# RWKV-7 recurrence of a hybrid diffusion trunk: strict products and decays moved ahead, rest products of group 0 moved into its own turn

## The chip, the cores and the metric
One core of one Trainium2 chip. The metric is the device time of one launch in microseconds (us), median of several runs. TensorE (PE) does the matrix products, VectorE (DVE), ScalarE (ACT) and GpSimd (POOL) the elementwise work, SyncE (SP) issues the transfers of this stage. Each engine runs its own queue in program order and waits only on semaphores.

## The reference
A trunk of two layers (DEPTH = 2) over 256 context and 256 latent tokens of width 1024: gated feed-forward half steps around a token mixer. The mixer of layer 0 is half a Hyena long convolution and half a two-directional RWKV-7 recurrence of 8 heads of 64:

```python
def rwkv7_scan(r, decay, k, v, kk, a, s0, reverse):
    def step(S, inp):
        r_t, w_t, k_t, v_t, kk_t, a_t = inp
        sa = jnp.einsum('bhvk,bhk->bhv', S, -kk_t)
        S = (S * w_t[:, :, None, :] + sa[..., None] * (kk_t * a_t)[:, :, None, :]
             + v_t[..., None] * k_t[:, :, None, :])
        return S, jnp.einsum('bhvk,bhk->bhv', S, r_t)
```
It runs over the context from a zero state, then over the latents from the context's final state, forward and backward. Layer 1 mixes with gated linear attention. All in float32.

## The kernel before
The recurrence is computed in chunks of 128 tokens: chunk index j = 0..3, in each chunk two halves hf of the heads, so 8 groups gi = 2j + hf. A group holds 4 heads in both directions d, 8 squares of 128x128. Per group:

- **Strict products** (`strict`, L1442): one product per square, of decayed keys `bk0` and receptions `ar`. DVE copies them under a mask into a home (`take_strict`, L2113). They are the matrix N of a triangular system.
- **Lane work**: SP stores the strict squares to `strict_kept` in DRAM (L612), loads the 16x16 diagonal blocks of both groups of a chunk back, one block to a partition (L616), DVE inverts them there (`lane_pairs`, `lane_level`, `lanes_out`, L2196 to L2245), SP stores them (L623) and loads them as squares into `tus` (`take_back`, L598, semaphores tu_in0 for even and tu_in1 for odd groups). This is done once per chunk, for its two groups together.
- **Doubling**: three levels, 4 to 6, widen the inverse from 16 to 128: products on PE (`widen_z`, L1559), copy by ACT (`z_out`), products (`widen`, L1574), masked copies by DVE (`double`, L2153).
- **Rest products** (`rest(gi, 0..2)`, L1460): the other three kinds of squares, each copied under a mask by DVE (`take_rest`, L2142); each waits for the copies of the one before it, as they share banks 6 and 7. **turn_keys** (L1488) transposes the keys of a chunk on PE, ACT copies them out (`keys_out`).
- **Right side, solve, outputs** (L1507, L1524, L1533) of the group before, run inside the turn of group gi; DVE adds them into state and result (`take_outputs`, L2178). The right side of gi-1 needs all three rests of gi-1.
- **Decays** (`decays_of(j, d)`, L906): 4 or 5 exponentials of ACT per direction, from which POOL makes `ar` and `bk0` of chunk j (`recurrence_slots`, L2454 to L2511) for the strict products.

The order is written out by hand for each engine. On PE before the loop: strict(0), strict(1), rest(0, 0..2), both turn_keys of chunk 0. Then the turn of group gi (L1600 to L1633): widen_z 4, right_side(gi-1), widen 4, solve(gi-1), widen_z 5, outputs(gi-1), widen 5, rest 0, widen_z 6, [even: strict(gi+2), turn_keys], rest 1, [even: strict(gi+3), turn_keys], widen 6, rest 2. DVE follows in the same order (L2248 to L2284), with `lane_pairs` and `lane_level(4)` of the next chunk ahead of `double(gi, 4)` in odd groups, and `lane_level(8)`, `lanes_out` behind `take_solution`. Strict products of both halves of chunks 1 to 3 use banks 2 and 3, so strict(gi+3) waits for the copy of strict(gi+2).

Of the kernel before, what the change touches and what calls it, by code (L numbers as in the profile page):

```python
# [23 lines left out]
P = 128  # L24
# [3 lines left out]
NT = 2 * SEG  # L28
# [59 lines left out]
LANE_LEVELS = 4  # L88
# [91 lines left out]
def program(nc, A, K, out):  # L180
    chunks, piece0, arrival, holder = plan()
    with ExitStack() as ctx:
# [158 lines left out]
        def strict_home(gi):  # L341

            return arena[:, 9216:10240] if gi % 2 == 0 else h[:, gi // 2 % 2 * 1024:(gi // 2 % 2 + 1) * 1024]

        def strict_of(gi):

            return strict_home(gi).rearrange("p (d h t) -> p d h t", d=2, h=4)
# [105 lines left out]

        def chunk_of(d, j):

            return j if d == 0 else j ^ 1
# [53 lines left out]
        def _(sp):  # L510
# [89 lines left out]
            def inverse_blocks():  # L600
# [8 lines left out]
                for j in range(4):  # L609
                    for gi in (2 * j, 2 * j + 1):  # L610
                        sp.wait_ge(S("a_done"), 2 * gi + 2)
                        sp.dma_start(square_rows(strict_kept, 8 * (gi % 2), 8),  # L612
                                     strict_home(gi).rearrange("p (q t) -> p q t", t=P)).then_inc(S("lane_moves"), 16)
                    sp.wait_ge(S("lane_moves"), 128 * j + 32)
# [4 lines left out]
                    for hf in range(2):  # L619
# [6 lines left out]
                        sp.wait_ge(S("lane_moves"), 128 * j + 96 + 32 * hf)  # L626
                        if 2 * j + hf < 7:
                            take_back(2 * j + hf)

# [53 lines left out]
        def _(act):  # L683
# [158 lines left out]
            def even_mixer():  # L842
# [123 lines left out]
                keys_out(0, 1)  # L966
                keys_out(0, 0)
                for gi in range(8):
                    j, hf = gi // 2, gi % 2
                    z_out(gi, 4)  # L970
                    if gi:
                        right_side_out(gi - 1)
                    z_out(gi, 5)
                    if hf == 0 and j < 3:
                        decays_of(j + 1, 0, 0, 5)
                        decays_of(j + 1, 1, 0, 5)
# [5 lines left out]
                    if hf == 0 and gi:  # L982
# [136 lines left out]
        def _(pe):  # L1119
# [207 lines left out]
            def even_mixer():  # L1327
# [114 lines left out]
                def strict(gi):  # L1442
# [5 lines left out]
                    elif hf == 0:  # L1448
                        pe.wait_ge(S("slots_a"), 4 * j)
                        pe.wait_ge(S("slots_b"), 4 * j - 2)  # L1450
                    else:
                        pe.wait_ge(S("a_done"), 2 * gi)
                    for d in range(2):
                        for cc in range(2):
                            for e, hp in enumerate(half_rows):
                                ins = mm(bank[(0 if j == 0 else 2) + e][:, (2 * d + cc) * P:(2 * d + cc + 1) * P],
# [102 lines left out]
                def widen_z(gi, lv):  # L1559
                    tu, ns = tus[gi % 2], strict_of(gi)  # L1560
                    if lv == LANE_LEVELS:
# [3 lines left out]
                        if gi < 2 or gi % 2:  # L1565
                            pe.wait_ge(S("bkt"), 4 * (gi // 2) + 4)
                    for d in range(2):
# [996 lines left out]
```

## Time and profile before

| | us |
|---|---|
| median of 3 runs | 2260.12 (2259.29 to 2265.28) |
| the profiled execution | 2261.72 |
| its span, first to last instruction | 2259.9 |
| TensorE busy in it | 2110.5 (93%) |
| VectorE, ScalarE, GpSimd busy | 858.9, 751.5, 920.6 |
| mean granted TensorE clock | 0.961 |

The page says that TensorE is busy 93% of the span and that the chain of work that ended last is 82% TensorE. The recurrence lies between about 711 and 976 us; there the 40-slice table of the page shows TensorE's clock at 0.6 to 0.9 in several slices and its busy share as low as 0.5, while nearly all other slices stand at 0.9.

### The profile page before, as it was taken

What the parts mean: (1) busy time and instruction counts of PE and PEld (TensorE: products, weight loads), DVE (VectorE), ACT (ScalarE), POOL (GpSimd) and SP (SyncE); (2) the same over time, 40 slices, a digit from 0 to 9 for tenths busy, and PEclk for the clock granted to TensorE, in tenths of its full rate; (3) what the DMA queues carried; (4) which work ended last, traced back from release to release, by engine and by line L of the source; (5) the groups of instructions that cost most, each with busy time, mean ns of one, the idle gap of its engine ahead of it and who ended that gap; (6) DMA issues with size and microseconds to landing.
All of it is one profiled execution on the core that took longest, in us unless ns stands there. A gap on an engine that the chain in (4) does not pass through costs nothing.

```text
span 2259.9 us, 30578 instructions
## 1 busy us (share of the span) xinstructions
PE 2110.5 (93%) x12951; PEld 1691.3 (75%) x12951; DVE 858.9 (38%) x1278; ACT 751.5 (33%) x1090; POOL 920.6 (41%) x421
## 2 busy tenths in 40 slices
PE   5999999989997599998999999899999989988997
PEld 2677877868845477766778778677888868988996
DVE  3323033262267355437230322733123166447123
ACT  1522122263342122246222221622222256456343
POOL 0434443444305111034334434343444435447884
PEclk9999999989998698889999999999999999999998
DMA  9554346212301322233643363256232212324551
GB/s 327 183 187 147 123 159 223 93 68 101 103 10 24 69 67 67 83 113 102 217 165 115 119 223 116 90 177 205 93 103 84 94 59 106 112 75 135 183 176 68
DMA packets 226567, 280.31 MB, mean 124 GB/s; under 512 B 37525, under 2 KB 192163, under 8 KB 226116
## 3 DMA queue, kind: packets, MB, share of 16 engines
q1 hardware_dynamic: 223642, 273.36, 36.7%
q10 hardware_dynamic: 2794, 5.04, 0.6%
q8 instruction: 102, 1.67, 0.3%
q14 instruction: 29, 0.24, 0.0%
HBM read 267.90 MB, written 10.49 MB: 123 GB/s over the span
## 4 chain that ended last, share of the span: by engine, by line
PE 82%; DVE 8%; DMA 4%; ACT 3%; issue 2%; SPq 0%; ACTq 0%; POOL 0%; DVEq 0%; POOLq 0%
PE psum L1121 81%; DVE rs L1947 1%; DMA arena<-inverse_kept 1%; DMA arena<-in_ada_w 1%; DMA h<-strict_kept 1%; DVE h L1926 1%; DMA strict_kept<-h 1%; DMA arena<-in_x 1%; ACT arena L773 1%; DVE arena L2148 0%; ACTq L685 0%; DVE h L2209 0%; DMA inverse_kept<-h 0%; ACT L836 0%; DVE h L2201 0%
## 5 line engine op out<-in xcount | busy, mean ns | idle before, releaser
L2423 POOL TENSOR_TENSOR w_lo<-arena,w_hi 128x1024 fp32r<-128x1024 f32 x332 | 814.8, 2459 | 1029.5 <-ACT w_hi L744 1027.5
L1121 PE MATMUL psum<-u_hi,w_hi 128*128 128x512 f32 (+1 forms) x1888 | 699.4, 371 | 38.6 <-issue 15.1
L1121 PE MATMUL psum<-u_hi,w_lo 128*128 128x512 f32 (+1 forms) x1888 | 689.5, 365 | 0.0
L1121 PE MATMUL psum<-u_lo,w_hi 128*128 128x512 f32 (+1 forms) x1888 | 674.7, 363 | 0.0
L744 ACT ACTIVATE w_hi<-arena 128x1024 fp32r<-128x1024 f32 x332 | 349.1, 1058 | 735.1 <-PE psum L1121 723.6
L1121 PEld LDWEIGHTS psum<-u_hi,w_hi 128*128 128x128 f32 x1888 | 362.3, 192 | 131.6 <-issue 28.4
L1121 PEld LDWEIGHTS psum<-u_hi,w_lo 128*128 128x128 f32 x1888 | 362.9, 192 | 54.6
L1121 PEld LDWEIGHTS psum<-u_lo,w_hi 128*128 128x128 f32 x1888 | 358.6, 190 | 53.3 <-issue 0.5
L1121 PE MATMUL psum<-arena 64*64 64x64 f32 (+12 forms) x3140 | 292.0, 296 | 49.8 <-DMA arena<-inverse_kept 18.3
L1121 PEld LDWEIGHTS psum<-arena 64*64 64x64 f32 (+5 forms) x3140 | 209.0, 168 | 125.0 <-issue 55.0
L1896 DVE TENSOR_TENSOR tmp<-psum,tmp 128x512 f32<-128x512 f32 (+1 forms) x88 | 54.9, 624 | 582.4 <-ACT tmp L798 582.4
L1121 PE MATMUL psum<-hid_hi,w_hi 128*128 128x512 f32 (+1 forms) x704 | 257.7, 366 | 1.7 <-POOL w_lo L2423 1.2
L1121 PE MATMUL psum<-hid_hi,w_lo 128*128 128x512 f32 (+1 forms) x704 | 255.6, 363 | 0.0
L1121 PE MATMUL psum<-hid_lo,w_hi 128*128 128x512 f32 (+1 forms) x704 | 255.6, 363 | 0.0
L1900 DVE TENSOR_TENSOR hid_lo<-tmp,hid_hi 128x512 f32 (+1 forms) x88 | 200.7, 2281 | 10.8
L1121 PEld LDWEIGHTS psum<-hid_hi,w_hi 128*128 128x128 f32 x704 | 133.0, 189 | 24.2 <-DVE mods L1833 1.7
L1121 PEld LDWEIGHTS psum<-hid_lo,w_hi 128*128 128x128 f32 x704 | 133.0, 189 | 21.2 <-issue 0.7
L1121 PEld LDWEIGHTS psum<-hid_hi,w_lo 128*128 128x128 f32 x704 | 133.0, 189 | 20.7
L798 ACT ACTIVATE tmp<-psum 128x512 f32<-128x512 f32 (+1 forms) x88 | 47.9, 544 | 301.2 <-PE psum L1121 301.2
L1910 DVE SCALAR_TENSOR_TENSOR h<-psum,mods,h 128x256 f32<-128x256 f32 x56 | 22.3, 475 | 197.6 <-PE psum L1121 197.6
L1926 DVE SCALAR_TENSOR_TENSOR h<-psum,mods,h 128x256 f32<-128x256 f32 x80 | 35.1, 475 | 143.9 <-PE psum L1121 143.9
L1121 PE MATMUL psum<-arena,rs 128*32 128x384 f32 x768 | 71.9, 492 | 2.6 <-DMA arena<-in_ada_w 2.6
(265 smaller groups left out, 1491.4 us busy)
## 6 DMA issues: line engine op xcount, KB each, us to landing
arena<-in_ada_w SPq DMA_DIRECT2D x48, 1536.0 KB, 6.8
arena<-in_ffn_wg SPq DMA_DIRECT2D x44, 1024.0 KB, 5.3
arena<-in_ffn_wu SPq DMA_DIRECT2D x44, 1024.0 KB, 7.9
arena<-in_ffn_wd SPq DMA_DIRECT2D x20, 2048.0 KB, 8.9
arena<-in_ev_w_in SPq DMA_DIRECT2D x6, 2048.0 KB, 7.7
arena<-in_od_w_in SPq DMA_DIRECT2D x6, 2048.0 KB, 8.1
arena<-in_ffn_wd SPq DMA_DIRECT2D x4, 1024.0 KB, 4.8
arena<-in_ev_w_out SPq DMA_DIRECT2D x2, 2048.0 KB, 9.8
```

What stands on the lines that cost most here:

```text
L744: act.activation(piece_shape(split_hi(pc), src), src, ACT.Copy).then_inc(S("hi_done"), 1)
L773: ins = act.activation(dst[:, k, s_], hs[:, k, s_], ACT.Identity, scale=modv[:, 24 * (g % 3) + 8 + k, s_:s_ + 1], bias=modv[:, 24 * (g % 3 ...
L798: act.activation(tmp[:, jf * NT:jf * NT + TN], bank[2 * jf][:, 0:TN], ACT.Silu)\
L1121: return pe.matmul(dst, w, x, start=first_, stop=last, skip_group_check=True)
L1896: ve.tensor_tensor(prod, bank[2 * jf + 1][:, 0:TN], prod, ALU.mult).then_inc(S("pairs_free"), 1)
L1900: ve.tensor_tensor(hid_lo[:, at], prod, hid_hi[:, at].bitcast(F32), ALU.subtract)\
L1910: ins = ve.scalar_tensor_tensor(out=hs[:, k, s_], in0=bank[k][:, lo:lo + SEG], scalar=modv[:, 24 * (g % 3) + 16 + k, s_:s_ + 1], in1=hs[:, ...
L1926: ins = ve.scalar_tensor_tensor(out=hs[:, k, s], in0=bank[b][:, lo:lo + SEG], scalar=modv[:, 24 * (g % 3) + 16 + k, s:s + 1], in1=hs[:, k, s],
L1947: ve.tensor_tensor(rs[:, 0:TN], rs[:, 0:TN], pair[p % 2], ALU.add).then_inc(S("sq_summed"), 1)
L2423: pool.tensor_tensor(piece_shape(split_lo(pc), src), src, piece_shape(split_hi(pc).bitcast(F32), src), ALU.subtract).then_inc(S("lo_done"), 1)
```

## The change
Four moves, with the buffers and semaphore counts that they need; the arithmetic is the same.

1. **Group 0 filled.** rest(0, 0..2) and the turn_keys of chunk 0, with their copies on DVE and ACT, move from before the loop into the turn of group 0, to the places that they have in the other groups. In their stead strict(2) and strict(3) stand before the loop; DVE takes them after `lanes_out` of chunk 0. hyena_out(1) on DVE moves between take_strict(0) and take_strict(1).
2. **Decays.** decays_of(1, *) run before the loop; decays_of(j+1, 0) and (j+1, 1) of groups 2 and 4 stand on either side of `right_side_out(gi-1)`, ahead of z_out(gi, 5), instead of behind it.
3. **Strict products around the outputs.** In groups 2 and 4, strict(gi+2) stands ahead of outputs(gi-1) and strict(gi+3) behind it. strict(5) and strict(7) write banks 0 and 1. Groups 2 and 6 get a home of their own in chunk 0 of the buffers `sgw`, which POOL zeroes with two added memsets.
4. **SP** stores the strict squares of a chunk as soon as the chunk before has been taken back (`keep_strict`); an even group's store is split into two.

```diff
+        def strict_by_half(gi):
+            if gi % 4 == 2:
+                flat = big[:, chunk_of(0, 0) * P:chunk_of(0, 0) * P + 1]
+                apart = 4 * NT + (chunk_of(1, 0) - chunk_of(0, 0)) * P
+                return bass.AP(tensor=flat.tensor, offset=flat.offset,
+                               ap=[flat.ap[0], [apart, 2], [2 * NT, 2], [NT, 2], [1, P]])
+            home = h[:, gi // 2 % 2 * 1024:(gi // 2 % 2 + 1) * 1024] if gi % 2 else arena[:, 9216:10240]
+        def strict_bank(gi):
+            return 2 if gi in (2, 3) or (gi > 3 and gi % 2 == 0) else 0
...
@@ sync, inverse_blocks
+                def keep_strict(j):
                     for gi in (2 * j, 2 * j + 1):
                         sp.wait_ge(S("a_done"), 2 * gi + 2)
...
+                keep_strict(0)
+                for j in range(4):
+                    sp.wait_ge(S("lane_moves"), 144 * j + 48)
...
+                        if j == 0 and hf:
+                            keep_strict(1)
+                        sp.wait_ge(S("lane_moves"), 144 * j + (192 if j == 0 and hf else 112 + 32 * hf))
                         if 2 * j + hf < 7:
                             take_back(2 * j + hf)
+                    if 0 < j < 3:
+                        keep_strict(j + 1)
@@ scalar
-                keys_out(0, 1)
-                keys_out(0, 0)
+                decays_of(1, 0, 0, 5)
+                decays_of(1, 1, 0, 5)
                 for gi in range(8):
                     j, hf = gi // 2, gi % 2
                     z_out(gi, 4)
+                    if hf == 0 and 0 < j < 3:
+                        decays_of(j + 1, 0, 0, 5)
                     if gi:
                         right_side_out(gi - 1)
+                    if hf == 0 and 0 < j < 3:
+                        decays_of(j + 1, 1, 0, 5)
                     z_out(gi, 5)
-                    if hf == 0 and j < 3:
-                        decays_of(j + 1, 0, 0, 5)
-                        decays_of(j + 1, 1, 0, 5)
...
-                    if hf == 0 and gi:
+                    if hf == 0:
                         keys_out(j, 1)
                         keys_out(j, 0)
@@ tensor
-                for r in range(3):
-                    rest(0, r)
-                turn_keys(0, 1)
-                pe.wait_ge(S("a_done"), 4)
-                turn_keys(0, 0)
+                strict(2)
+                strict(3)
                 for gi in range(8):
                     j, hf = gi // 2, gi % 2
+                    ahead = hf == 0 and 0 < j < 3
...
                     widen_z(gi, 5)
+                    if ahead:
+                        strict(gi + 2)
                     if gi:
                         outputs(gi - 1)
+                    if ahead:
+                        strict(gi + 3)
                     widen(gi, 5)
-                    if gi:
-                        rest(gi, 0)
+                    rest(gi, 0)
                     widen_z(gi, 6)
-                    if hf == 0 and j < 3:
-                        strict(gi + 2)
-                    if gi and hf == 0:
+                    if hf == 0:
                         turn_keys(j, 1)
-                    if gi:
-                        rest(gi, 1)
-                    if hf == 0 and j < 3:
-                        strict(gi + 3)
-                    if gi and hf == 0:
+                    rest(gi, 1)
+                    if hf == 0:
                         pe.wait_ge(S("zs"), 2 * PE_LEVELS * (gi + 1))
                         turn_keys(j, 0)
...
-                    if gi:
-                        rest(gi, 2)
+                    rest(gi, 2)
@@ vector
                 take_strict(0)
+                hyena_out(1)
                 take_strict(1)
-                hyena_out(1)
...
-                for r in range(3):
-                    take_rest(0, r)
                 lane_pairs(0)
                 lane_level(4)
                 lane_level(8)
                 lanes_out()
+                ve.wait_ge(S("nm_zero"), 5)
+                take_strict(2)
+                take_strict(3)
...
+                    if hf == 0 and 0 < j < 3:
+                        take_strict(gi + 2)
                     if gi:
                         take_outputs(gi - 1)
+                    if hf == 0 and 0 < j < 3:
+                        take_strict(gi + 3)
                     double(gi, 5)
-                    if gi:
-                        take_rest(gi, 0)
+                    take_rest(gi, 0)
...
@@ gpsimd, recurrence_slots
+                for d in range(2):
+                    ins = pool.memset(part(sgw[d], d, 0), 0.0)
+                ins.then_inc(S("nm_zero"), 1)
```

The waits that go with it: in groups 2 and 4 `widen(gi, 5)` waits for take_strict(gi+2) and `widen_z(gi, 6)` for take_strict(gi+3); strict(gi) of the groups 5 and 7 waits for the copy by ACT of level 5, which frees banks 0 and 1.

## Rows read from the trace of the kernel before
**Rows 1.** Windows from right side to right side: stretch, length, busy per engine, PEclk, DMA.
```profile
750.10:770.80 20.70, 13.72 (x290) 12.48 (x290) 6.43 (x14) 5.83 (x16) 7.38 (x6) 0.68 0.25 78
770.80:800.50 29.70, 23.79 (x388) 19.14 (x386) 16.16 (x41) 4.19 (x14) 1.40 (x2) 0.83 0.36 72
800.50:826.60 26.10, 25.74 (x434) 22.08 (x434) 12.36 (x26) 9.24 (x26) 8.56 (x7) 0.93 0.28 81
826.60:854.30 27.70, 21.93 (x382) 17.84 (x384) 16.14 (x41) 3.23 (x12) 2.28 (x2) 0.94 0.34 60
854.30:883.60 29.30, 28.94 (x444) 24.85 (x440) 12.36 (x26) 9.85 (x27) 7.63 (x7) 0.83 0.24 73
883.60:909.90 26.30, 23.33 (x382) 19.71 (x384) 16.08 (x41) 3.17 (x12) 2.49 (x2) 0.87 0.36 62
```

**Rows 2.** Chain that ended last, before the loop: start us, us, what.
```profile
724.69 1.34 DVE arena L2151 x2
...
731.70 1.34 DVE arena L2148 x2
```

**Rows 3.** The same chain, 743 to 794, in finer pieces.
```profile
743.93 6.17 DMA arena<-inverse_kept
...
756.04 0.72 ACT arena L926 x2
...
763.01 2.09 PE psum L1121 x16
...
774.84 3.86 DMA h<-strict_kept
...
793.59 0.33 DVE arena L2166
```

**Rows 4.** Windows inside group 2 and group 4, columns as in rows 1.
```profile
804.00:807.50 3.50, 3.50 (x62) 3.38 (x62) 0.77 (x2) 0.66 (x2) 0.00 (x0) 0.52 0.00 0
...
855.30:865.50 10.20, 10.20 (x97) 9.26 (x96) 1.53 (x4) 0.66 (x2) 0.00 (x0) 0.50 0.01 2
```

**Rows 5.** Timeline, VectorE, before the loop: start, us, work, count.
```profile
733.08 0.78 DVE L2236 COPY h<-h 32x256 f32<-32x256 f32 x2
```

**Rows 6.** Timeline, SyncE's queue, before the loop.
```profile
722.04 1.70 SPq L616 DMA_DIRECT2D h<-strict_kept  x2
```

**Rows 7.** DMA issues, 705 to 980: count, KB each, us to landing.
```profile
strict_kept<-arena SPq DMA_DIRECT2D x4, 512.0 KB, 3.2
...
arena<-inverse_kept SPq DMA_DIRECT2D x8, 0.5 KB, 6.3
```

**Rows 8.** Timeline, TensorE, group 1; in brackets idle before, releaser.
```profile
770.78 7.84 PE L1121 MATMUL psum<-arena 64*128 64x64 f32 x112
783.03 1.30 PE L1121 MATMUL psum<-arena,h 32*32 32x32 f32 x32 [4.42 <-DVE arena L2166]
```

**Rows 9.** Timeline, TensorE, group 3 into group 4.
```profile
837.38 0.44 PE L1121 MATMUL psum<-arena,h 32*32 32x32 f32 x16 [2.98 <-DVE arena L2166]
...
853.42 1.77 PE L1121 MATMUL psum<-arena 64*64 64x64 f32 x37 [1.49 <-DMA arena<-inverse_kept]
```

**Rows 10.** Timeline, all engines, group 2.
```profile
799.10 1.28 POOL L2510 TENSOR_TENSOR arena<-arena,rs 128x512 f32<-128x512 f32 x1 [33.79 <-PE psum L1121]
...
804.49 0.66 ACT L950 ACTIVATE arena<-psum 128x256 f32<-128x256 f32 x2 [3.97 <-PE psum L1121]
...
809.84 0.42 DVE L2175 COPY arena<-psum 128x256 f32<-128x256 f32 x1 [0.47 <-PE psum L1121]
...
815.28 0.29 DVE L2185 TENSOR_TENSOR arena<-arena,psum 128x128 f32<-128x128 f32 x1 [1.75 <-PE psum L1121]
...
816.02 1.16 PE L1121 MATMUL psum<-arena,h 64*128 64x128 f32 x16
...
822.55 1.32 DVE L2118 COPY_PREDICATED h<-masks,psum 128x512 f32<-128x512 uint8 x2
```

**Rows 11.** Chain that ended last, group 3, lane work.
```profile
838.65 0.94 DVE h L2209
```

More of the change, by code:

```diff
@@ L608, in inverse_blocks @@
                 sp.wait_ge(S("h_moves"), 48)
-                for j in range(4):
+                def keep_strict(j):
                     for gi in (2 * j, 2 * j + 1):
                         sp.wait_ge(S("a_done"), 2 * gi + 2)
-                        sp.dma_start(square_rows(strict_kept, 8 * (gi % 2), 8),
-                                     strict_home(gi).rearrange("p (q t) -> p q t", t=P)).then_inc(S("lane_moves"), 16)
-                    sp.wait_ge(S("lane_moves"), 128 * j + 32)
+                        if gi % 2:
+                            sp.dma_start(square_rows(strict_kept, 8, 8),
+                                         strict_by_half(gi).rearrange("p d c e t -> p (d c e) t")).then_inc(S("lane_moves"), 16)
+                        else:
+                            for d in range(2):
+                                sp.dma_start(square_rows(strict_kept, 4 * d, 4),
+                                             strict_by_half(gi)[:, d].rearrange("p c e t -> p (c e) t"))\
+                                    .then_inc(S("lane_moves"), 16)
+                keep_strict(0)
+                for j in range(4):
+                    sp.wait_ge(S("lane_moves"), 144 * j + 48)
                     for dst in (lane_n, lane_p[:, 0:256]):
@@ L1455, in strict @@
                             for e, hp in enumerate(half_rows):
[L1456 removed]
+                                ins = mm(bank[strict_bank(gi) + e][:, (2 * d + cc) * P:(2 * d + cc + 1) * P],
                                          bk0[j % 2][hp, d, 2 * hf + cc], ar[hp, j % 2, d, 2 * hf + cc, 0], True, True)
@@ L1564, in widen_z @@
                             pe.wait_ge(S("a_done"), 4)
-                        if gi < 2 or gi % 2:
+                        if gi % 2:
                             pe.wait_ge(S("bkt"), 4 * (gi // 2) + 4)
+                    if lv == 6 and gi in (2, 4):
+                        pe.wait_ge(S("a_done"), 2 * (gi + 4))
                     for d in range(2):
@@ L1570, in widen_z @@
                         for hh in range(4):
-                            ins = by_parts(lv, bank[d][:, hh * P:(hh + 1) * P], ns[:, d, hh], tu[:, d, 1 - d, hh], d, 1 - d, d)
+                            ins = by_parts(lv, bank[d][:, hh * P:(hh + 1) * P], strict_of(gi, d, hh), tu[:, d, 1 - d, hh], d, 1 - d, d)
                         ins.then_inc(S("z_mm"), 1)
@@ L1575, in widen @@
                     tu = tus[gi % 2]
-                    if lv == LANE_LEVELS and gi % 2 and gi < 7:
+                    if lv == LANE_LEVELS and gi == 0:
+                        pe.wait_ge(S("a_done"), 8)
+                    if lv == 5 and gi in (2, 4):
                         pe.wait_ge(S("a_done"), 2 * (gi + 3))
@@ L2273, in even_mixer @@
                             out_lo(1, yhy[:, k], k, NT)
-                    if hf == 0 and j < 3:
-                        take_strict(gi + 2)
-                    if gi:
-                        take_rest(gi, 1)
-                    if hf == 0 and j < 3:
-                        take_strict(gi + 3)
+                    take_rest(gi, 1)
                     double(gi, 6)
-                    if gi:
-                        take_rest(gi, 2)
+                    take_rest(gi, 2)
                 take_solution(7)
@@ L2488, in recurrence_slots @@
                     pool.tensor_tensor(ar[:, 0, d, :, 1], part(zr, d, 0), decays[d][1], ALU.mult).then_inc(S("slots_a"), 1)
+                for d in range(2):
+                    ins = pool.memset(part(sgw[d], d, 0), 0.0)
+                ins.then_inc(S("nm_zero"), 1)
                 for j in range(3):
```

24 lines of the change are left out of this document (12 added, 12 removed).

## The prediction
> **What bounds the kernel now.** I read the page first: TensorE (PE) is busy 93% of the span, so an edit pays only where PE waits or runs at its lower clock. In the 40 slices that is the recurrence. Then I cut that stretch where the right side of each group starts, the one point that every group has [rows 1]: group 0 takes 20.7 us, groups 1 to 5 take 29.7, 26.1, 27.7, 29.3 and 26.3. Groups 2 and 4 run the same instructions, with 3.2 us between them. Then the chain of waits [rows 2, 3]: up to 733 us it is a ladder of PE products and DVE copies (the rests of group 0), then the lane work and its transfers to 750, PE, ACT's decays and POOL's slots for strict(2), strict(2) and (3), and up to 778.7 the transfers on which DVE's lane work waits. Short windows give the clock [rows 4]: it stands at the lower level, 1.2 GHz, for 3.5 us in group 2 and for 10.2 in group 4, which begins behind a PE pause of 1.49 us [rows 9]. The two groups thus price it: 3.2 us for 6.7 us more, **0.48 us per us at 1.2 GHz**. The timelines give the pauses [rows 5, 8, 9, 10].
>
> **Part 1, group 0.** DVE starts the lane work at 733.08 with no pause before it [rows 5]: it came from the third take_rest, which began at 731.70 [rows 2]. Its data were asked for at 722.04, the second load issued by 723.74 [rows 6]; such a load took 3.86 us in the chain [rows 3], so they are there by 726.3 to 727.6. With the rests gone DVE is free at about 723: all that precedes them ends before 724.69 [rows 2], and hyena_out(1), two small products, now lies in the time in which DVE waited for strict(1). So the lane work starts near 726.5, **6.6 us earlier** (5.5 to 6.8), and the squares land at 743.5 instead of 750.1 [rows 3]; the lane work and transfers between, 733.08 to 750.10, stay.
>
> Into that gap go strict(2), strict(3) and what they need. ACT's decays of chunk 1 can start at 723, when bk1 is made. From the first decay, 756.04, to strict(2), 763.01, passed 7.0 us [rows 3], so strict(2) can run at 730. Its copy queues behind lanes_out (733.9), then strict(3), 2.09, and its copy, 1.34 [rows 2, 3]: done near 739, under the load. Cost nothing; without that cover some 5 us. POOL's two memsets lie where it idles.
>
> Group 0 itself took 20.7 us [rows 1]. The wait for POOL and the two stricts leave it. The rests and key turns come in. Built from pieces: ACT had copied level 5 out and began the decays at 756.04 [rows 3], 5.9 us into the group; widen 5 and double 5 take some 1.6 more, so 7.5 us to there; from the end of double 5 to the next right side an odd group shows 6.6 us (793.9 to 800.5: three rests and their copies) [rows 1, 3]; the two key turns are 8 transposes each, about as long as 16 instructions of a strict product, 1.16 us [rows 10], so 2.3 us of PE, some 0.7 of it under DVE's copies. Sum 15.7 (15.1 to 16.8). So the right side of group 0 starts at 743.5 + 15.7 = 759.2 instead of 770.8: **-11.6** (-9.5 to -12.5).
>
> **Part 2, odd groups.** In group 1 PE ends widen 4 at 778.6 and waits 4.42 us [rows 8], as `double(1, 4)` is queued behind lane_pairs, which waited for the load until 778.7 [rows 3]. Now the strict squares of chunk 1 are stored from about 742 on; a store lands in 3.2 us, the load of squares in 6.3 [rows 7], the lane loads in 3.9. In turn: stores by 748, tu_in1 by 755.5, lane loads by 757.5: before 759.2. The wait is gone. In group 3 PE waited 2.98 us for the same reason [rows 9], and 0.22 for the second direction. Now strict(5) is taken about 4 us earlier than 822.55 [rows 10], so the lane loads land with the start of group 3, and those 3.2 us go. Group 5 had no such pause and took 26.3. What is late next: DVE's lane work, 3.9 us behind take_solution, then SP's store and load: in group 3 from 838.65 [rows 11] to 853.42 [rows 9], 14.8 us, of which the last 1.49 PE stood idle. That chain starts with the solution, so it moves along with the group, and the pause before the next even group **stays, and now comes before group 2 as well**. Odd groups therefore lie between 27.7 - 3.2 = 24.5 and 26.3; I take 25.4 for all three: 76.2 against 83.7, **-7.5**.
>
> **Part 3, even groups.** Strict(gi+2) moves from the tail, where PE waits on DVE's copies, to the head, where PE has no pause: +1.1 us each in groups 2 and 4 (rest(2, 0), 16 instructions of the same shape, took 1.16 [rows 10]). The tail does not shrink by as much: take_strict(gi+3), 1.33 us, now precedes double 5, on which widen_z 6 waits; counting through outputs' end, strict 1.1, copy 1.35, double 1.4, widen_z, turn, rest 1 and 2 with their copies gives 11.3 us, what it is now (815.28 to 826.6) [rows 1, 10]. Are the slots there? In group 2 POOL's two bk1 products, from 799.10 at 1.28 each, free ACT's decays at 801.6; the right side is done at 804.5, and four POOL operations of 1.28 give 809.6; strict(4) comes up behind solve and widen_z 5, when DVE takes the solution at 809.84 [rows 10]. Yes, by under 1 us; if not, up to 1.5 us each. Group 2 now begins behind a pause, so I price it as group 4: 29.3 + 1.1 = 30.4 against 26.1, **+4.3**; group 4 **+1.1**. Low end for group 2: 27.2, if its clock holds. Groups 6 and 7: no edit that costs, 0.
>
> In this trace the 10.2 us at 1.2 GHz follow a pause of 1.49 us, the 3.5 us in group 2 none of that length [rows 4, 9]: this is why group 2 is priced as group 4. The Trainium skill, TensorE: Matmul & The Clock Gate, section "HAM oscillation — how this bites in real kernels", has the same order of events for waits on DMA, and by it part of what part 2 gains is paid back in group 2.
>
> **Sum.** -11.6 - 7.5 + 4.3 + 1.1 = -13.7 us. The profiled execution gives 2261.7 - 13.7 = 2248.0; the median stands 1.6 lower, so 2246.4, rounded **2246.5**. Its own range: odd groups 24.5 to 26.3 (±2.7), group 0 +2.1/-0.9, group 2 down to 27.2 (-3.2), late slots +3: 2240 to 2253.
>
> **The rivals.**
> *Clock holds.* Fewer pauses might keep the clock at 2.4 GHz nearly throughout. If each group keeps only the 3.5 us at 1.2 GHz that group 2 has now, groups 2, 4 and 6 save 6.7 us of it each against my forecast, odd groups some 1.5 each: 25 x 0.48 = 12 us less: 2234.5. For it: group 2 as it is. Against it: the pause behind the lane chain stays.
> *The queue of transfers.* The three stores of keep_strict(1) stand ahead of the load for group 1, and the lane loads behind it. I have them ready 2 us ahead of use. If each lands as late as the slowest (some 2 us more per step, the room between 722.04 and the latest bound above) and the lane start gives only 5.5, group 1 waits 3 to 4 us at reduced clock and the total is near 2253.
> *Slower.* Pauses remain in every group, and the stretch from right side to outputs, in which all the rows of low clock lie, grows by the strict products; the clock could stay low for 17 us of a group, where it now has between 3.5 and 10.2 [rows 4], about 7. Price 6 groups x 10 x 0.48 = 29, less 14.8 that the earlier start and the lane waits give: 2274. It turns to a loss from some 30 us more at 1.2 GHz than now. Against it: group 2 recovers within 3.5 us [rows 4]. The skill's same page, "A second HAM failure mode: psum-queue depth-cycling", has short pauses between bank turns make the clock oscillate; no row here has it through a whole group.
>
> **How the numbers follow.** Forecast 0.60, clock holds 0.18, queue 0.16, slower 0.06. The range takes the forecast's own and reaches towards both neighbours: 2236 to 2256. A measurement can tell about 0.3%, 6.8 us, from no change. Faster than 2253.3: forecast, clock, and 0.08 of the queue case: 0.86. Within: the rest of the queue case, 0.08. Slower by more: 0.06.
>
> **What would show it.** Squares of group 0 landed near 743.5 and its right side near 759; no PE pause over 1 us for lanes in groups 1 and 3, and these 24.5 to 26.3 us long; a PE pause of 1.5 to 2.5 us on the square load ahead of group 2, then about 10 us at 1.2 GHz; groups 2 and 4 near 30. Wrong would be: lane_pairs(0) after 729, strict(4) waiting for POOL, group 2 back at 26 (forecast too high), or PE waiting for tu_in1.

## The result: 0.26% faster, a third of the gain that was forecast

The changed kernel takes 2255.78 us (median of 20 runs, 2252.86 to 2261.89) beside 2260.10 for the kernel before (20 runs, 2251.61 to 2273.38): a ratio of 0.9974 (0.9963 to 0.9986), 4.3 us less. The forecast was 13.6 less. A second comparison of the same program (run a0 below) gave 0.9964 (0.9948 to 0.9981), 8.0 us less. The profiled execution took 2255.55 us, span 2253.7. That is faster, but even 8.0 us falls short. The kernel before takes 2261.72 us in its profile, so this pair of profiles is 6.2 us apart, and the account below adds up to that.

**The profile after**, cut as in [rows 1] where the right side of each group starts. The first line is the stretch from the first strict product to group 0, and the last is group 7 with what follows it up to the next stage. Columns as in [rows 1].

```profile
711.90:748.30 36.40, 7.63 (x64) 6.48 (x64) 22.85 (x41) 5.42 (x10) 11.07 (x10) 0.51 0.34 72
748.30:764.60 16.30, 15.30 (x306) 13.44 (x306) 7.91 (x17) 5.09 (x12) 0.00 (x0) 0.83 0.65 148
764.60:792.40 27.80, 26.41 (x386) 22.00 (x386) 16.44 (x41) 3.50 (x13) 1.41 (x2) 0.75 0.23 49
792.40:820.10 27.70, 26.39 (x434) 21.90 (x434) 12.41 (x27) 9.70 (x26) 8.56 (x7) 0.94 0.38 88
820.10:845.00 24.90, 21.10 (x384) 17.62 (x384) 16.31 (x41) 3.36 (x12) 2.49 (x2) 0.95 0.26 55
845.00:875.30 30.30, 29.70 (x438) 25.18 (x434) 12.40 (x27) 9.70 (x26) 7.46 (x6) 0.82 0.35 80
875.30:899.20 23.90, 21.13 (x384) 17.62 (x384) 16.33 (x41) 3.36 (x12) 2.50 (x2) 0.96 0.27 57
899.20:927.10 27.90, 27.38 (x402) 23.16 (x400) 11.93 (x26) 8.23 (x21) 0.00 (x0) 0.79 0.37 124
927.10:966.40 39.30, 37.45 (x425) 28.45 (x425) 11.12 (x24) 5.66 (x14) 0.00 (x0) 0.83 0.15 55
```

The recurrence as a whole takes 254.5 us; in the kernel before, the same cut gives 264.9 (38.5 to group 0, then 20.7, 29.7, 26.1, 27.9, 29.1, 26.6, 27.2 and 39.1). So the recurrence became 10.4 us shorter, of the 13.7 forecast, and all other stages, which the change doesn't touch, took 4.2 more (span less recurrence: 1995.0 before, 1999.2 after). There are two questions: where 3.3 us went inside the recurrence, and where 4.2 came from outside it.

**Inside: the start.** The squares of group 0 were to land at 743.5 and landed at 748.3. This is the chain that ended last in the changed kernel; columns are start, us, what:

```profile
722.05 3.91 DMA h<-strict_kept
726.05 1.44 DVE h L2262
...
738.51 0.67 SPq L643
739.22 2.60 DMA inverse_kept<-h
741.91 6.37 DMA arena<-inverse_kept
```

The load landed at 725.96 and the lane work began at 726.05, against the 726.5 of the forecast. But it ran until 738.5: 12.4 us, where the kernel before took 7.4 for the same instructions (733.08 [rows 5] to 740.5). The timeline of VectorE, and then of GpSimd, shows which ones, and beside what:

```profile
726.05 2.80 DVE L2262 COPY h<-h 32x256 f32<-32x256 f32 x2 [2.97 <-DMA h<-strict_kept]
728.89 1.12 DVE L2265 COPY h<-h 128x8 f32<-128x8 f32 x1
730.05 1.18 DVE L2250 TENSOR_TENSOR h<-h 128x8 f32<-128x8 f32 x1
731.26 1.19 DVE L2252 TENSOR_TENSOR h<-h 128x8 f32<-128x8 f32 x1
732.49 0.17 DVE L2254 TENSOR_TENSOR h<-h 128x8 f32<-128x8 f32 x1
```

```profile
724.78 1.27 POOL L2525 TENSOR_TENSOR arena<-arena 128x512 f32<-128x512 f32 x1 [9.29 <-ACT arena L950]
...
728.59 1.40 POOL L2527 TENSOR_TENSOR h<-arena 128x512 f32<-128x512 f32 x1
...
731.17 1.26 POOL L2532 TENSOR_TENSOR arena<-arena,tmp 128x512 f32<-128x512 f32 x1
```

From 724.78 to 732.43 GpSimd makes six products of chunk 1, of which three are shown. In that time each VectorE instruction lasts 1.1 to 1.4 us, about one GpSimd product, though three of the five handle 8 elements a partition. The first one behind it, 732.49, is back at 0.17. In the kernel before, the same five took 0.78 (two copies, [rows 5]) and 0.17 to 0.18: 1.30 us against 6.29 here. Its first line behind the copies, and the last of its lane work:

```profile
733.89 0.18 DVE L2239 COPY h<-h 128x8 f32<-128x8 f32 x1
...
740.12 0.37 DVE L2245 COPY h<-h 128x256 f32<-128x256 f32 x1
```

**These 5.0 us account for the 4.8 by which the squares came late.** TensorE's timeline shows the rest of the start, and the pauses on the squares (the loads of the inverse from `inverse_kept`) ahead of groups 2, 4 and 6:

```profile
730.13 2.08 PE L1146 MATMUL psum<-arena,h 64*128 64x128 f32 x16 [13.09 <-POOL h L2527]
739.77 2.08 PE L1146 MATMUL psum<-arena,h 64*128 64x128 f32 x16 [7.56 <-DVE arena L2144]
...
791.09 2.18 PE L1146 MATMUL psum<-arena 64*64 64x64 f32 x39 [0.19 <-DMA arena<-inverse_kept]
...
843.15 3.21 PE L1146 MATMUL psum<-arena 64*64 64x64 f32 x38 [2.72 <-DMA arena<-inverse_kept]
...
897.31 1.97 PE L1146 MATMUL psum<-arena 64*64 64x64 f32 x32 [1.69 <-DMA arena<-inverse_kept]
```

Strict(2) ran at 730.13 (forecast 730). The 4.42 and 2.98 us on lane_pairs of [rows 8, 9] are gone. The pauses on the squares are there, 2.72 before group 4 and 1.69 before group 6, but only 0.19 before group 2: group 1 ran longer itself, at a granted clock of 0.75.

**A sum to read the runs by.** Two things in a window are not work: the time in which TensorE is idle (length less PE busy) and the time lost to the clock, length x (1 - PEclk). I take the idle time over all windows of the recurrence, and the clock's loss over those from group 0 on. All figures are us; PEclk is given to 0.01, so the clock's loss is good to about 1 us.

| us | recurrence | idle | clock | what is left | all other stages |
|---|---|---|---|---|---|
| before | 264.9 | 49.6 | 35.6 | 179.7 | 1995.0 |
| before, second profile (b0) | 261.4 | 53.2 | 29.1 | 179.1 | 1993.8 |
| before, third (b2) | 267.7 | 52.9 | 35.7 | 179.1 | 1994.5 |
| changed | 254.5 | 42.0 | 31.6 | 180.9 | 1999.2 |
| changed, second (a0) | 254.4 | 42.3 | 31.9 | 180.2 | 1997.9 |
| changed, third (a1) | 260.8 | 43.7 | 36.8 | 180.3 | 1994.8 |

What is left, the products at full clock, is the same within 2 us in both kernels. The change took some 9 us of idle time (a mean of 51.9 to one of 42.7) and left the clock's share about where it was (33.5 and 33.4); and that share moves by 5 to 7 us between profiles of one program. In the edited kernels below, what is left goes from 176.1 (d1) to 183.6 (l2), although TensorE's products are the same; so a split of one profile is good to a few us too. The -10.4 of one pair of profiles is therefore itself good to a few us only.

### The profile page after: what moved, and what is told of

Same layout as the page of the kernel before. It is cut to its first block, busy times and chain, and to the rows that moved or that the text cites. A ratio compares the mean times of both kernels' runs of the same rounds, so it can differ in the third digit from the quotient of the medians.

```text
span 2253.7 us, 30591 instructions
## 1 busy us (share of the span) xinstructions
PE 2112.6 (94%) x12951; PEld 1691.6 (75%) x12951; DVE 861.0 (38%) x1278; ACT 751.8 (33%) x1090; POOL 922.5 (41%) x423
## 4 chain that ended last, share of the span: by engine, by line
PE 84%; DVE 7%; ACT 3%; DMA 3%; issue 2%; ACTq 0%; POOL 0%; SPq 0%; DVEq 0%
PE psum L1146 83%; DVE rs L1973 1%; DMA arena<-inverse_kept 1%; DMA arena<-in_ada_w 1%; DMA arena<-in_x 1%; DVE h L1952 1%; ACT arena L797 1%; ACTq L709 0%; DVE arena L2174 0%; DMA inverse_kept<-h 0%; ACT L860 0%; DVE h L2235 0%; PE psum L1162 0%; PE psum L1520 0%; ACT arena L1094 0%
## 5 line engine op out<-in xcount | busy, mean ns | idle before, releaser
L1146 PE MATMUL psum<-u_hi,w_hi 128*128 128x512 f32 (+1 forms) x1888 | 699.2, 370 | 38.5 <-issue 15.0
L1926 DVE TENSOR_TENSOR hid_lo<-tmp,hid_hi 128x512 f32 (+1 forms) x88 | 198.7, 2258 | 10.8
L1952 DVE SCALAR_TENSOR_TENSOR h<-psum,mods,h 128x256 f32<-128x256 f32 x80 | 35.1, 475 | 144.8 <-PE psum L1146 144.8
```

What stands on the lines that cost most here:

```text
L1146: return pe.matmul(dst, w, x, start=first_, stop=last, skip_group_check=True)
L1926: ve.tensor_tensor(hid_lo[:, at], prod, hid_hi[:, at].bitcast(F32), ALU.subtract)\
L1952: ins = ve.scalar_tensor_tensor(out=hs[:, k, s], in0=bank[b][:, lo:lo + SEG], scalar=modv[:, 24 * (g % 3) + 16 + k, s:s + 1], in1=hs[:, k, s],
```

## The experiments

**The kernels again: a0, b0, a1, b2.** No edit. They are there for the spread.

a0: 

> The changed kernel once more, nothing edited, to see which stretch of it repeats. Theory 1 (the recurrence gives 10.6 us, and the 4.5 us that the unchanged stages took more in the first profile are the scatter of one execution): recurrence from the first strict product to the last output again 254.3 us within 1, the other stages anywhere between 1992 and 2001 us. Theory 2 (the changed recurrence makes later stages slower, through transfers or the clock): the other stages again near 1999, 4 us above the kernel before.

a0 measured 2254.87 us (median of 12, 2250.52 to 2262.07), ratio 0.9964; recurrence 254.4, start 36.4: the recurrence of this second profile is within 0.1 us of the first, though groups differ by up to 0.4. The other stages took 1997.9, which fits both theories.

b0: 

> The kernel before, unedited, a second profile. Theory 1 (the difference in the unchanged stages between the first two profiles is scatter, and the length of single groups hangs on when the clock falls): all groups that pause at the same places, single groups 1 to 4 us apart from the first profile, recurrence within 4 us of 264.9, other stages between 1994 and 2000 us. Theory 2: recurrence and other stages within 0.5 us of the first profile.

b2: 

> The kernel before, a third profile. Theory 1: single groups 1 to 4 us apart from the other profiles, recurrence within 4 us of 264.9, other stages between 1994 and 2000 us. Theory 2: all within 0.5 us.

a1: 

> The changed kernel, a third profile. Theory 1: recurrence 254 within 1 to 2 us, other stages between 1994 and 2000, not always at the 1998 to 1999 of the first two.

b0 took 2256.95 us, b2 2264.03, a1 2257.37 (one run each), recurrences 261.4, 267.7 and 260.8. The starts repeat (38.7 and 38.6; 36.3), the groups don't. For the kernel before that is theory 1 (b0's other stages, 1993.8, lie just under its bound); for a1 the 254 within 1 to 2 us that was expected is missed by 5 us or more. Group 2 of the changed kernel took 27.7 in the profile above and 33.5 in a1; this is its line there:

```profile
791.80:825.30 33.50, 32.90 (x435) 27.95 (x433) 12.36 (x27) 9.66 (x26) 7.46 (x6) 0.72 0.31 72
```

TensorE is busy nearly throughout in both (26.4 of 27.7 and 32.9 of 33.5), at 0.94 there and 0.72 here. In a1 the pause of 3.12 us on the squares stood ahead of the group, as forecast.

**Who lengthened the lane work: p1 and p2 take GpSimd away, b1 puts it there in the kernel before.** p1 lets GpSimd wait until the lanes of chunk 0 are out:

```diff
                         pool.wait_ge(S("rates"), 1)
+                        pool.wait_ge(S("lanes"), 1)
```

> GpSimd's six products of chunk 1 wait until VectorE's first lane work is done. Theory 1 (the two engines hold each other up, the lane work lost 5 us to it): the lane work takes 7.4 us again, as in the kernel before, instead of 12.4, and the squares of group 0 land near 743.5 instead of 748.3; the strict products of chunk 1 then come later, near 739, so TensorE starts group 0 near 746 and the gain is about 2 us. Rival (VectorE was slow because its data came in late or in pieces): lane work again 12 us and group 0 starts later than 748.3.

p2 gives the four products that strict(2) and (3) need to VectorE, behind lanes_out, and leaves GpSimd the two others:

```diff
+                ve.wait_ge(S("rates"), 1)
+                for d in range(2):
+                    ve.wait_ge(S("exped"), 2 + d + 1)
+                    ve.tensor_tensor(ar[:, 1, d, :, 0], chunk(kk, chunk_of(d, 1)), decays[d][0], ALU.mult)\
+                        .then_inc(S("slots_a"), 1)
+                    ve.tensor_tensor(bk0[1][:, d], chunk(aa[d], chunk_of(d, 1)), decays[d][2], ALU.mult)\
+                        .then_inc(S("slots_b"), 1)
...
-                        pool.wait_ge(S("rates"), 1)
+                        pool.wait_ge(S("slots_a"), 4)
+                        pool.wait_ge(S("slots_b"), 2)
                     for d in range(2):
+                        if j == 0:
+                            continue
...
```

> The four products that strict(2) and strict(3) need are made by VectorE behind lanes_out (0.7 us each), GpSimd makes only the other two, after them. Theory 1: lane work 7.4 us, strict products and their copies done near 743, squares of group 0 land near 743.5: group 0 starts 4.8 us earlier than in the changed kernel, recurrence near 249.5 us, whole near 2251. Rival: no change, or slower by the 2.8 us that VectorE spends.

b1, in the kernel before: six GpSimd products at the moment at which the lane work starts, into a buffer that is written anew before it is used.

```diff
+                pool.wait_ge(S("r_done"), 6)
+                for d in (0, 1, 0, 1, 0, 1):
+                    pool.tensor_tensor(bk0[1][:, d], part(zr, d, 0), part(zr, d, 0), ALU.mult).then_inc(S("pool_steps"), p.step())
+                    pool.wait_ge(S("pool_steps"), p.n)
```

> The kernel before, with one thing added: six further GpSimd products of 128x512, whose result is overwritten later, run while VectorE does the lane work of chunk 0. Theory 1 (VectorE's small operations on SBUF alone wait for a running GpSimd operation): the lane work takes 4 to 6 us longer than 7.4, its first operations about 1.2 us each instead of 0.2 to 0.4, and all of it shows on the start of group 0, 43 us from the first strict product instead of 38.6. Rival (the two engines don't disturb each other; in the changed kernel it was the data): lane work 7.4 us, nothing else changed.

p1: 2249.55 us (6 runs), ratio to before 0.9939 (0.9914 to 0.9963). p2: 2249.03, 0.9934 (0.9909 to 0.9959). b1: 2266.12 (10 runs), 1.0028 (1.0006 to 1.0050). VectorE's timeline in p1:

```profile
724.45 0.77 DVE L2262 COPY h<-h 32x256 f32<-32x256 f32 x2 [2.82 <-DMA h<-strict_kept]
725.25 0.18 DVE L2265 COPY h<-h 128x8 f32<-128x8 f32 x1
...
731.49 0.38 DVE L2271 COPY h<-h 128x256 f32<-128x256 f32 x1
```

The lane work takes 7.4 us again (724.45 to 731.87), and the start 31.9 us (p2: 31.6) in place of 36.4. The forecast had 31.9 (711.6 to 743.5). In p1 strict(2) and (3) run only at 737.06 and 740.62, as expected, but group 0 starts at 742.6 and not near 746: they still lie under the load, and the gain on a0, measured beside it, is 5.3 us and not 2. The profiled execution of p1 was the fastest of its six (2244.59). And b1, VectorE, then GpSimd:

```profile
736.36 0.90 DVE L2239 COPY h<-h 128x8 f32<-128x8 f32 x1
737.29 0.17 DVE L2224 TENSOR_TENSOR h<-h 128x8 f32<-128x8 f32 x1
737.50 0.90 DVE L2226 TENSOR_TENSOR h<-h 128x8 f32<-128x8 f32 x1
738.43 0.17 DVE L2228 TENSOR_TENSOR h<-h 128x8 f32<-128x8 f32 x1
```

```profile
734.85 6.97 POOL L2491 TENSOR_TENSOR h<-arena 128x512 f32<-128x512 f32 x6 [18.93 <-DVE arena L2148]
```

The start grew from 38.5 to 42.6 us in a kernel in which nothing else was changed, and the lane work from 7.4 to 11.6. VectorE's instructions alternate between 0.17 and 0.90 us: those that come up while a product runs wait for its end, those that follow in the gap don't. GpSimd's six, 1.04 to 1.24 us each, show no such loss; they read one operand twice, so they can't be set beside the 1.26 of p1's products, which run with VectorE idle. In the changed kernel the six add up to 7.86 us, 0.3 more than in p1. So the cause is the overlap itself, neither the load nor the queue of transfers. b1's first short instructions took 0.90 where about 1.2 was expected; its start, 42.6, was expected at 43. The whole kernel became 3.9 us slower than its neighbour, in step with the 4.1 of the start.

With it gone the forecast's stages are met, two of them just outside their bounds. p2, from group 0 on:

```profile
743.60:758.90 15.30, 14.29 (x304) 12.47 (x304) 7.85 (x16) 5.03 (x12) 0.00 (x0) 0.90 0.68 157
758.90:784.10 25.20, 21.16 (x384) 17.64 (x384) 16.40 (x41) 3.44 (x12) 2.48 (x2) 0.94 0.26 54
784.10:814.00 29.90, 29.30 (x434) 24.82 (x432) 12.39 (x27) 9.67 (x26) 7.47 (x6) 0.83 0.34 81
814.00:838.00 24.00, 21.15 (x384) 17.65 (x384) 16.35 (x41) 3.39 (x12) 2.48 (x2) 0.95 0.27 57
838.00:868.20 30.20, 29.65 (x434) 25.16 (x432) 12.34 (x26) 9.63 (x26) 7.46 (x6) 0.82 0.34 80
868.20:892.40 24.20, 21.20 (x386) 17.66 (x386) 16.37 (x41) 3.43 (x12) 2.48 (x2) 0.95 0.26 57
```

Forecast: 15.7, 25.4, 30.4, 25.4, 30.4, 25.4. Only groups 3 and 5 lie outside their bounds, 0.5 and 0.3 us under the 24.5 given. TensorE waits 2.91 us for the squares ahead of group 2, as forecast. The recurrence takes 247.4, 2 under what was expected of p2.

**What the strict move is worth: s1.** In groups 2 and 4 the strict products, both halves, and their copies go back to the places, banks and waits of before; everything else is as changed. TensorE's part for the first half:

```diff
-                    if ahead:
-                        strict(gi + 2)
...
+                    if ahead:
+                        strict(gi + 2)
...
```

> The changed kernel with strict(4) to strict(7) and their copies back behind widen_z 6 and between the rests, in banks 2 and 3; decays and group 0 stay as changed. Theory (moving them costs the even groups 1.1 us each and gives 3 us in group 3, 0 to 1 in group 5): groups 2 and 4 near 26.5 and 29, group 3 near 28 with a TensorE pause near 3 us at its level 5; recurrence 0 to 1 us longer than changed. Rival (the gain of groups 1 and 3 comes from a better clock alone): group 3 stays at 25.

2257.00 us (10 runs), 0.9967 (0.9945 to 0.9989): in the time no difference from the changed kernel can be told. In the profile the recurrence is 261.6, 7.1 more, where 0 to 1 was expected: groups 3 and 5 take 28.3 and 26.3 (24.9 and 23.9), group 2 29.7 (27.7), group 4 29.7 (30.3). Of the 7.1, idle time is 2.1 (44.1 against 42.0) and the clock 7.4 (39.0 against 31.6), less 2.4 of the rest. The pause of 3 us that was expected in group 3 did not come: TensorE's idle time in that group is 4.0 us, in the changed kernel 3.8. And the added idle time lies in group 1 (4.4 against 1.4), ahead of the first product that was moved. What s1 does show is a wait of VectorE. These are TensorE's right side and the start of VectorE's lane work in group 3 of s1, then the right side in the changed kernel:

```profile
821.86 10.84 PE L1146 MATMUL psum<-arena 64*128 64x64 f32 x112 [0.36 <-DVE arena L2170]
...
827.97 0.77 DVE L2258 COPY h<-h 32x256 f32<-32x256 f32 x2 [6.17 <-DMA h<-strict_kept]
```

```profile
820.07 7.84 PE L1146 MATMUL psum<-arena 64*128 64x64 f32 x112 [0.36 <-DVE arena L2174]
```

VectorE again waits for the load, as in the kernel before (6.56 us there), and not at all in the changed kernel, where the lane work starts at 820.05. `double`'s copies end 11.0 us into the group, as in the kernel before (11.4), and the next products of TensorE start 10.8 us into it (10.8 before, 7.8 changed). But TensorE spent these 3 us on its 112 products at a lower clock, and not in a pause. So at the clock of the changed kernel the wait would have cost about 3 us (an estimate, 10.84 less 7.84); at the clock of this execution it is hidden. How much of the 7.1 belongs to the move and how much to the clock of that one execution is not shown.

**What the decays' place is worth: d1.** The decays of chunk j+1 go back behind z_out(gi, 5):

```diff
                     z_out(gi, 4)
+                    if gi:
+                        right_side_out(gi - 1)
+                    z_out(gi, 5)
                     if hf == 0 and 0 < j < 3:
                         decays_of(j + 1, 0, 0, 5)
-                    if gi:
-                        right_side_out(gi - 1)
-                    if hf == 0 and 0 < j < 3:
                         decays_of(j + 1, 1, 0, 5)
-                    z_out(gi, 5)
```

> The changed kernel with the decays of chunks 2 and 3 back behind z_out 5; all else as changed. Theory (the early decays are what lets strict(gi+2) stand ahead of the outputs): TensorE waits about 6 us for GpSimd ahead of strict(4) and strict(6), groups 2 and 4 are 6 us longer each, recurrence near 266 us, no better than the kernel before. Rival (TensorE has enough other delay there): under 2 us each.

2271.82 us (10 runs), 1.0045 (1.0023 to 1.0066). TensorE's timeline and the window of group 2:

```profile
810.78 10.82 PE L1145 MATMUL psum<-arena 64*128 64x128 f32 x176 [7.43 <-POOL arena L2526]
```

```profile
791.10:830.70 39.60, 31.57 (x436) 26.36 (x434) 12.39 (x27) 9.68 (x26) 7.42 (x6) 0.76 0.26 61
```

Strict(4) waits 7.43 us for the slots, and group 2 takes 39.6 us in place of 27.7, group 4 39.7 in place of 30.3. The idle time is 16.6 more than in the changed kernel, the recurrence 18.5 (273.0 where 266 was expected, as the two groups grew by 11.9 and 9.4 us and not by 6 each). The early decays are thus what makes the strict product at the head of a group possible: without them the whole change is slower than the kernel before. In the changed kernel strict(4) waits 0.72 us for a GpSimd product (at 801.44): the "under 1 us" of the forecast was there, and a little missing.

**A better kernel: l1, l2, l3.** The forecast named what is late next: the lane work of an odd group, in which lane_level(8) stands behind take_solution. l1 puts all of it and lanes_out ahead of double 4, on top of p2. l2, also on top of p2, puts only the first half there:

```diff
-                def lane_level(m):
+                def lane_level(m, halves=(0, 1)):
...
+                    if 0 in halves:
+                        products(m, (lane_n, 0, m), (lane_v, m, m))
+                        sums(lane_block(lane_n, m, 0, 0, "qrc"), m)
+                    if 1 in halves:
+                        products(m, (lane_v, 0, 0), (lane_n, 0, 0))
+                        sums(lane_block(lane_v, m, 0, m, "qrc"), m)
...
+                        lane_level(8, (0,))
...
-                        lane_level(8)
+                        lane_level(8, (1,))
```

> On p2_vector_makes_slots: in odd groups lane_level(8) and lanes_out stand ahead of double 4 instead of behind take_solution. Theory (the pause before groups 2, 4 and 6 is the chain lane work, store, load, which starts with the solution): squares land some 4.5 us earlier, the pauses of 1.7 to 2.7 us before groups 4 and 6 go, and with them part of the stretch at 1.2 GHz, 3 to 5 us each from the next group; against it double 4 comes 1 to 2 us later in groups 3 and 5. Net 4 to 10 us less: 238 to 243 us of recurrence. Rival (double 4 is what is late next): no gain, odd groups 2 us longer.

> On p2_vector_makes_slots: only the first half of lane_level(8) stands ahead of double 4, into the 1.6 us in which VectorE is idle there. Theory: squares land 1.75 us earlier at no cost, the pauses before groups 4 and 6 fall to under 1 us; 1 to 4 us less recurrence than 247.4. Rival: the low clock stays all the same and only 1 us is gained.

l3 is l2's edit on the changed kernel, without p2:

> Half of lane_level(8) ahead of double 4, on the changed kernel itself, without the edit to GpSimd's products. Theory (two losses that add up, the start and the square loads): start of group 0 stays 36.3 us after the first strict product, groups 1 to 6 together near the 144.7 us of l2_half_lane_level instead of 162.4, recurrence near 236 us, whole near 2236. Rival (the 17 us came from the two edits together, as a better phase of the clock): groups 1 to 6 above 155.

l1: 2239.96 us (6 runs), 0.9912 (0.9880 to 0.9944). **l2: 2230.47 us (2227.81 to 2232.04, 6 runs), 0.9866 (0.9836 to 0.9895)**, better than both kernels. Its recurrence is 16.9 us shorter than p2's, where 1 to 4 was expected; l1's, 244.1, is just outside its 238 to 243. l3: 2246.87 (2235.88 to 2250.59, 6 runs), 0.9936 (0.9915 to 0.9957), less gain than expected: groups 1 to 6 took 160.8 us in its profile, which is the rival's side of 155. That profile is of the slowest of its six runs (2250.59); the fastest, 2235.88, is what the theory expected. The sum from above:

| us | recurrence | idle | clock | what is left |
|---|---|---|---|---|
| p1 | 248.8 | 39.9 | 28.8 | 180.1 |
| p2 | 247.4 | 38.2 | 28.3 | 180.9 |
| l1 | 244.1 | 34.3 | 27.5 | 182.3 |
| l2 | 230.5 | 33.5 | 13.4 | 183.6 |
| l3 | 254.1 | 38.2 | 35.1 | 180.8 |

The half level takes 4 to 5 us of idle time in both places (38.2 to 33.5; 42.0 to 38.2): the pauses on the squares shrink to 0.38, 1.24 and 0.59 us in l2. The rest of l2's 16.9 us is the clock (14.9, less 2.7 that what is left grew), and in this execution of l3 the clock gave nothing. So what l2's edit is worth by itself is the 4 to 5 us; the larger gain came with the clock, and the forecast of l2 had not seen it. Two windows of each, groups 1 and 4, l2 and then l3:

```profile
757.60:779.40 21.80, 20.33 (x386) 16.85 (x386) 16.32 (x41) 3.34 (x12) 1.40 (x2) 1.00 0.28 62
...
830.50:857.40 26.90, 26.30 (x436) 22.27 (x434) 12.38 (x27) 9.68 (x26) 7.69 (x7) 0.94 0.38 90
```

```profile
763.20:791.00 27.80, 26.30 (x385) 21.95 (x386) 16.46 (x41) 3.77 (x13) 1.38 (x2) 0.75 0.23 49
...
842.60:876.30 33.70, 33.11 (x434) 28.12 (x432) 12.34 (x27) 9.66 (x26) 7.47 (x6) 0.72 0.31 72
```

In l2 groups 1, 5 and 6 run at 1.00. Its six runs all had a mean granted clock of 0.968 to 0.971 and lie within 4.2 us; those of l3 ranged from 0.961 to 0.968 over 14.7 us, the fastest with the highest clock. So l2 reached that clock in all six runs, l3 in one of six. The two ran on different chips: the kernel before took 2262.19 us on l2's (23 runs) and 2257.10 on l3's (11 runs), so a share of the chip in this isn't ruled out. Why l2 keeps its clock is open: l1, on the same chip as l2 and with as little idle time (34.3 us), had 0.962 to 0.968.

**Outside the recurrence: 4.2 us.** The stages behind it are the same program in all kernels. Two stretches at the same distance from its end, in the first profile of before, then in the changed kernel:

```profile
1839.90:1854.90 15.00, 14.45 (x52) 10.43 (x51) 10.82 (x17) 14.78 (x27) 2.16 (x1) 0.82 0.00 1
...
2038.90:2048.90 10.00, 6.16 (x34) 5.78 (x35) 7.71 (x23) 9.23 (x19) 2.90 (x2) 0.66 0.01 2
```

```profile
1829.80:1844.80 15.00, 13.38 (x42) 10.12 (x43) 11.85 (x19) 14.78 (x27) 0.38 (x1) 0.69 0.00 1
...
2028.80:2038.80 10.00, 4.30 (x13) 3.13 (x13) 6.52 (x15) 7.35 (x13) 6.01 (x3) 0.58 0.00 1
```

In the first 15 us the granted clock was 0.69 in place of 0.82, and TensorE got through 42 instructions in place of 52; in the last 10 it was 0.58 for 0.66. Followed from one VectorE instruction to its like in the other trace, the changed kernel falls behind by some 1.6 us near 1837, by 0.5 near 1878 and by 1.7 between 2010 and 2100, and stays there. From the end of the recurrence to the end of the span nine of the fourteen profiles take 1283.3 to 1284.0 us (before, b0, b2, b1, a1, p1, s1, l1, l3), four take 1287.2 to 1287.4 (changed, a0, p2, l2), and d1 takes 1285.5. All four profiles of the kernel before, b1 among them, are in the first set. Of the changed kernel two profiles are in the second and one, a1, in the first, and its variants are in both. So the change doesn't force the longer stages; whether it makes them more likely, and what sets them off, is open.

## Why the prediction was wrong, point by point

- **The step that failed** is in part 1: "the lane work and transfers between, 733.08 to 750.10, stay", with "Cost nothing" for what was put beside them. I priced GpSimd's products of chunk 1, if at all, as work on an idle engine and moved VectorE's lane work with its old durations. Side by side they cost VectorE 5.0 us, on the path to the squares. p1 and p2 take the overlap away in two different ways, and the start falls to 31.9 and 31.6 us; b1 makes it in the kernel before, +4.1. The Trainium skill, SBUF — State Buffer, section "Who interferes with whom", states the rule that I did not weigh: a VectorE copy in a 2-port mode, or a VectorE instruction with two inputs in SBUF beside a GpSimd instruction that reads SBUF, contends for a shared pair of ports, and the second to issue "**fully blocks**" until the first is done. The trace agrees: 0.17 us became 1.1 to 1.2 beside products of 1.26 to 1.40. The runs show the overlap as the cause; that the ports are what the two engines share is the page's account, and no run here tests it, though the copies out of PSUM that were not held up (last section) fit it.
- Part 1, the rest: lane start 726.05 (forecast 726.5, right), strict(2) at 730.13 (730, right). Strict(3)'s copy ended at 743.2, not 739, as the lane work ahead of it was late; it still lay under the load. Group 0 took 16.3 us (15.7, in its bounds), and 15.6 and 15.3 in p1 and p2. Part 1 as a whole: 38.5 + 20.7 = 59.2 became 36.4 + 16.3 = 52.7, **-6.5 for -11.6**. These 5.1 us are the largest of the misses.
- Part 2: 29.7 + 27.9 + 26.6 = 84.2 became 27.8 + 24.9 + 23.9 = 76.6, **-7.6 for -7.5**. Size right and both waits gone; in group 3 the lane work finds its load landed because the strict product stands earlier (in s1 VectorE waits 6.17 us for it again). The split was not right, as group 1 ran at a clock of 0.75 and took 27.8 (forecast at most 26.3).
- Part 3: groups 2 and 4, 55.2, became 58.0, **+2.8 for +5.4**. The mechanism that I gave group 2, a pause ahead of it and then low clock, did not come about in this profile (0.19 us; the low clock fell into group 1) but did in a1 (3.12 us, 33.5) and p2 (2.91 us, 29.9). The term that did not come is the clock's: over the two groups its loss was about 7.1 us in both kernels, where I had added 3.2, while idle time and what is left grew by 2.8, for the 2.2 of the strict products at the head. s1 without them has 59.4 in the two groups, but 11.9 of it is the clock's loss, so the windows alone say nothing on the +1.1.
- Groups 6, 7 and the tail: +0.9 for 0. Together -6.5 - 7.6 + 2.8 + 0.9 = -10.4.
- Outside the recurrence I took 0; the profile has +4.2, of which 3.9 lie behind it, in stretches of lower clock. With it the two profiles are 6.2 us apart for 13.7: of the 7.5 that are missing, part 1 has 5.1 and the other stages 4.2, the last groups 0.9, and parts 2 and 3 give 2.7 back. The cause of the 4.2 stays open.
- The rivals. *The queue of transfers* would have shown a late load; the lane work of group 1 started at 764.57, right behind VectorE's last copy, with no wait for its load, so its mechanism is out, though the time that it gave (2253) is the nearer one. *Clock holds* is out for the change. In l2, another kernel, groups 1, 5 and 6 ran at 1.00, and its 2230.5 us are near the 2234.5 of this rival, but the pause that it named had been shortened by an edit that the forecast didn't have. *Slower* is out.

With GpSimd moved aside the forecast's number would have held: 2246.5 beside 2249.55 and 2249.03, and 0.9940 as a ratio beside 0.9939 and 0.9934. That it fits so closely is in part luck. In their profiles the recurrence is 16.1 and 17.5 us shorter than before, not 13.7, mostly in the odd groups (74.9 and 73.4 us together, forecast 76.2), and in p2 the other stages, forecast unchanged, give 4.4 of it back.

## What to carry to other kernels

Before work is moved "under" a wait, list every instruction that will then run beside the path, on every engine, and ask of each pair of VectorE and GpSimd whether both work in SBUF: a chain of many short VectorE instructions was the worst neighbour here for long GpSimd products, as each of them waited for the rest of a product. GpSimd's work that nothing needs for a while is then cheaper behind a semaphore than at once. And where TensorE's clock moves within a stage, split a difference into idle time and clock before giving it to an edit; here a single profile's stage moved by 6 us with no edit at all.

## What the runs showed of the hardware that was not expected

- A VectorE instruction of 0.17 us beside GpSimd products took 0.90 in b1 and up to 1.19 us in the changed kernel; GpSimd's own products went from 1.26 to 1.40 at most. Nearly the whole cost fell on VectorE: 5.0 us against 0.3 on GpSimd.
- Copies out of PSUM showed no such loss. In group 2 of the changed kernel the same kind of products runs beside them, and they take what they take elsewhere, 0.42 to 0.45 us. VectorE, then GpSimd:

```profile
798.65 0.43 DVE L2192 COPY_PREDICATED arena<-masks,psum 128x256 f32<-128x256 uint8 x1
799.33 0.42 DVE L2201 COPY arena<-psum 128x256 f32<-128x256 f32 x1 [0.25 <-PE psum L1146]
```

```profile
798.80 1.27 POOL L2525 TENSOR_TENSOR arena<-arena,tmp 128x512 f32<-128x512 f32 x1
```

- The recurrence of one and the same program took 254.5 and 260.8 us (changed), 261.4, 264.9 and 267.7 (before), with a clock's loss between 29.1 and 36.8; the stages behind it took about 1283.6 us in nine profiles and 1287.3 in four.
- The pauses alone don't tell where the clock drops. Ahead of group 4 a pause of 1.24 us in l2 was followed by a granted clock of 0.94 in the group, one of 2.72 in the changed kernel by 0.82; but group 5 of the kernel before held 3.0 us of idle time in one profile and 4.0 in b0, and group 6 behind it ran at 0.82 and at 1.00.
